# Attention: how an item's inverse row sums reach the head rows before its output is scaled

### What does this kernel compute?

```python
# branch A
p = jnp.exp(s - m)
w = p / (p.sum(axis=-1, keepdims=True) + jnp.exp(sk - m))
return jnp.einsum('bnkgqs,bnskd->bnqkgd', w.astype(v.dtype), v)
# branch B
w = jax.nn.softmax(s, axis=-1)
return jnp.einsum('bhqs,bshd->bqhd', w.astype(v.dtype), v)
```

### What was edited?

`spread` was two fp32 products, each with one column of `row_inv`, broadcast along 64 columns, as weights and the identity as moving operand. Now VectorE writes both columns, each repeated 64 times, into a new tile `wide_inv` (68 x 128), and TensorE transposes that tile once. The tile has two buffers; VectorE waits for the reciprocal before the copy and, from item 2 on, for the transposition two items earlier.

```diff
+        wide_inv, nxt = tensor("wide_inv", [ROWS, 2, 2, HD], nxt)
...
             def spread(i):
-                pe.wait_ge(inv_done, i + 1)
+                pe.wait_ge(inv_done, 2 * (i + 1))
                 if i:
                     pe.wait_ge(o_done, i)
                 col = 256 * (i % 2) + INV_COL
-                for h in range(2):
-                    mm = pe.matmul(psum[HD * h:HD * (h + 1), PV_BANK, col:col + ROWS],
-                                   row_inv[:, i % 2, h:h + 1].to_broadcast([ROWS, HD]), ident[0:ROWS, 0:ROWS], start=True, stop=True)
-                mm.then_inc(spread_full, 1)
+                pe.transpose(psum[:, PV_BANK, col:col + ROWS], wide_inv[:, i % 2, :, :].rearrange("p h n -> p (h n)"),
+                             ident[0:ROWS, 0:ROWS]).then_inc(spread_full, 1)
...
             def inverses(i):
                 dve.wait_ge(exp_done, 2 * i + 2)
                 dve.reciprocal(row_inv[:, i % 2, :], row_sum[:, i % 2, :]).then_inc(inv_done, 1)
+                dve.wait_ge(inv_done, 2 * i + 1)
+                if i >= 2:
+                    dve.wait_ge(spread_full, i - 1)
+                dve.tensor_copy(wide_inv[:, i % 2, :, :],
+                                row_inv[:, i % 2, :].rearrange("p (h n) -> p h n", n=1).to_broadcast([ROWS, 2, HD])).then_inc(inv_done, 1)
```

### What does the profiler show before the change?

One profiled execution on the slowest core, in us unless ns is written; L12 is line 12 of the kernel. 1 busy time (PEld: TensorE's weight loads), 2 busy tenths in 40 slices (PEclk: granted clock), 3 DMA queues, 4 the chain that ended last, 5 costly groups with the idle time before them and its releaser, 6 DMA issues.

```text
span 1071.0 us, 15302 instructions; the slowest of 8 cores (1065.7 to 1071.0 us)
## 1 busy us (share of the span) xinstructions
PE 1059.3 (99%) x6012; PEld 888.9 (83%) x6012; DVE 672.7 (63%) x991; ACT 388.1 (36%) x607; POOL 267.7 (25%) x215
## 2 busy tenths in 40 slices
PE   8999999999999999999999999999999999999998
PEld 6688888888888888888888888778887769999998
DVE  4798637667575765687777776856785874333213
ACT  5543333433434344331244446513225454200002
POOL 0014232322313223004133344503042770100000
PEclk9999999999999999999999999999999999999999
DMA  8112321542344254796266552113757545888883
GB/s 267 61 40 79 118 79 42 175 138 97 120 147 131 76 177 138 240 306 220 98 192 195 173 168 85 59 64 121 196 186 213 177 150 166 283 282 283 273 286 126
DMA packets 70399, 172.14 MB, mean 161 GB/s; under 512 B 6836, under 2 KB 26364, under 8 KB 67428
## 3 DMA queue, kind: packets, MB, share of 16 engines
q1 hardware_dynamic: 69424, 168.66, 48.8%
q10 hardware_dynamic: 904, 2.51, 0.8%
HBM read 141.79 MB, written 30.47 MB: 161 GB/s over the span
## 4 chain that ended last, share of the span: by engine, by line
PE 84%; DVE 7%; issue 1%; ACT 1%; DVEq 0%; ACTq 0%
PE psum L634 60%; PE psum L834 15%; DVE head_root L1913 3%; PE psum L960 3%; PE psum L901 1%; PE psum L931 1%; PE psum L915 1%; PE psum L966 1%; PE psum L806 1%; PE psum L1019 1%; DVE k_t L1915 1%; DVE k_t L1929 1%; DVE h L1549 1%; DVE k_t L1889 0%; ACT head_root L1354 0%
## 5 line engine op out<-in xcount | busy, mean ns | idle before, releaser
L634 PE MATMUL psum<-h,up_hi 128*128 128x512 f32 x616 | 190.3, 389 | 0.0
L634 PE MATMUL psum<-h,gate_hi 128*128 128x512 f32 x560 | 172.5, 389 | 0.2 <-DVE silu_gate L1645 0.2
L634 PE MATMUL psum<-operand,unit_hi 128*128 128x512 f32 x448 | 138.4, 390 | 0.1
L634 PEld LDWEIGHTS psum<-h,up_hi 128*128 128x128 f32 x616 | 115.5, 188 | 24.8 <-DVE h L1507 0.9
L634 PEld LDWEIGHTS psum<-h,gate_hi 128*128 128x128 f32 x560 | 105.0, 188 | 22.5 <-issue 0.6
L1748 DVE SCALAR_TENSOR_TENSOR x<-psum,x 128x512 f32<-128x512 f32 x144 | 97.6, 687 | 36.7 <-PE psum L634 26.3
L634 PE MATMUL psum<-h,up_lo 128*128 128x512 f32 x304 | 118.3, 389 | 0.0
L634 PE MATMUL psum<-h,gate_lo 128*128 128x512 f32 x280 | 108.9, 389 | 0.0
L634 PEld LDWEIGHTS psum<-operand,unit_hi 128*128 128x128 f32 x448 | 83.7, 188 | 18.5 <-issue 0.9
L634 PE MATMUL psum<-operand,unit_lo 128*128 128x512 f32 x224 | 87.2, 389 | 0.0
L834 PE MATMUL psum<-h_own,plain 128*128 128x136 f32 x608 | 75.3, 279 | 0.0
(11 more groups left out here) (285 smaller groups left out, 2115.1 us busy)
## 6 DMA issues: line engine op xcount, KB each, us to landing
plain<-plain_units SPq DMA_DIRECT2D x64, 512.0 KB, 5.0
w_raw<-plain_units SPq DMA_DIRECT2D x29, 512.0 KB, 5.0
operand<-hidden_parts SPq DMA_DIRECT2D x12, 1024.0 KB, 7.6
up_raw<-ffn_units SPq DMA_DIRECT2D x22, 512.0 KB, 4.8
gate_raw<-ffn_units SPq DMA_DIRECT2D x20, 512.0 KB, 4.5
hidden_differences<-t_rows SPq DMA_DIRECT2D x8, 1024.0 KB, 7.7
operand_raw<-hidden_differences SPq DMA_DIRECT2D x16, 512.0 KB, 6.0
unit_raw<-ffn_units SPq DMA_DIRECT2D x64, 128.0 KB, 4.0
```

The lines of the kernel that those rows point to most:

```text
L634: mm = pe.matmul(out, w, m, start=first and n == 0, stop=last and n == 2, skip_group_check=onto)
```

### How long did it take before?

| what | before |
| --- | --- |
| time, median of 3 executions | 1074.92 us |
| executions | 1069.73, 1074.92, 1237.41 us |
| time of the profiled execution | 1072.77 us |
| its span (slowest core; all cores) | 1071.0 us (1065.7 to 1071.0 us) |
| granted TensorE clock, mean of each core | 0.995 to 1.000 |
| busy, whole span | PE 99%, DVE 63%, ACT 36%, POOL 25% |
| attention, 811 to 903 us: PE, DVE, ACT, POOL busy | 90.06, 58.15, 46.57, 45.67 us of 92.00 us |

### What happened to the run time?

The edit hardly moved the run time (+0.23%).

| | before | after |
| --- | --- | --- |
| median of 22 executions each, us | 1071.45 | 1074.65 |
| ratio to before, 95% interval | | 1.0023 [1.0015, 1.0032] |
| profiled execution, span of the slowest core, us | 1071.0 | 1072.9 |
| mean of the eight cores' spans in it, us | 1068.3 | 1068.5 |

The changed kernel is slower, by 0.23%, 2.5 us.

A forecast was written before the change was run, and what follows sets the result against it. TensorE's own work was taken to set an item's time, except where VectorE comes late. -3.2 (TensorE) + 1.8 (paced items) + 0.25 (last item) gave about -1.2 us: 1071.3 us from about 1072.5, range 1067.5 to 1076.0 us.

The forecast's parts named there:

- TensorE loses about 0.2 us an item: Attention, 16 items: the spreading products' 0.27 us goes, one transposition of 0.08 us comes; 3.2 us less over 16.
- The copy fits in the slack and costs nothing: Plain items: 0.94 us from reciprocal to products, less 0.15 us of reciprocal, hides a copy of 0.2 to 0.3 us.
- +1.8 us in the items that VectorE paces: About four branch B items: each loses its 0.2 us gain and pays about 0.25 us for the copy.
- the strongest way to end slower: VectorE paces all nine items with late norms: 9 x 0.45 us + 0.25 us against 3.2 us, +1.1 us, 1073.6 us.
- the nearest shape: The 128x136 copy out of PSUM at 294 ns, from which the new copy was estimated at 0.2 to 0.3 us.

### Why was the prediction wrong?

The forecast was 1.2 us faster, 1071.3 us from a level of 1072.5 us. The change made the kernel 0.23% slower (ratio 1.0023 [1.0015, 1.0032], medians 1071.45 and 1074.65 us). The time lies within the range that was given, the direction was missed.

**The main cause.** VectorE's new copy of the inverse row sums, from SBUF to SBUF, does not run while GpSimd has one of its bias sums under way. Alone it takes 0.22 us; issued during a sum of 2.35 us it ends with the sum and takes up to 2.23 us, and TensorE, which needs it for the transposition, waits: 6.3 us in attention on the slowest core, 2.6 to 6.3 us over the eight, where the slowest core had waited 0.6 us for the inverses before. With the reciprocal's output, the copy's input, moved to PSUM and the sums left whole, every copy took 0.29 us and the kernel ran at 1069.2 us, 2.1 us faster than before and 4.9 us faster than with the copy within SBUF (ratios 0.9977 and 1.0023). With GpSimd's branch B sums cut from 1024 to 8 columns, which leaves out that branch's mask, and the copy left in SBUF, the changed kernel was 5.5 us faster than the kernel before with the same cut (1065.54 against 1071.02 us). The Trainium skill, page "SBUF — State Buffer", section "Who interferes with whom", states this rule of an exclusive pair of ports; these two runs and the lengths of the copies agree with it.

**"TensorE loses about 0.2 us an item": right in kind, too small.** The prediction took the pair of spreading products at 0.27 us, from the chain of waits, and one transposition at 0.08 us. In items of branch A that nothing disturbed the period fell from 4.41 to 4.07 us, 0.34 us. The products in four records also cost time at their seams: from the last turns to the next fill it took 0.60 us, and 0.30 us with one record. The transposition without the copy, both heads scaled by the first head's inverse, made the kernel 3.3 us faster (1067.98 against 1071.3 us); the prediction's terms came to 3.2 us less 0.2 us on four paced items, 2.4 us.

**"The copy fits in the slack and costs nothing" in plain items: the step that failed.** In items that VectorE does not pace, the copy's whole time was put at nothing. The slack between reciprocal and products was read rightly, about 0.8 us, and an undisturbed copy does take 0.22 us, as estimated. But its length was taken from a copy out of PSUM, which GpSimd does not hold. Beside GpSimd's sums it took up to 2.23 us, far over the slack, in plain items too (1.75 us in one of branch A). With the copy added to the kernel before, TensorE waiting for it but nothing reading it, the kernel was 6.5 us slower (1077.76 us); the prediction had 1.25 us for the copy's time, 0.25 us in each of four paced items and in the last one.

**"+1.8 us in the items that VectorE paces".** This was four times a lost gain of 0.2 us and a copy of 0.25 us. For a copy that nothing holds, the 1.25 us of copies in all is not contradicted: with the copy from PSUM the kernel was 1.2 us slower than with none (1069.2 against 1067.98 us by the medians, though the intervals of the two ratios overlap). It was the wrong term to look at. So was the strongest way to end slower that the prediction had, VectorE pacing all nine items with late norms, 1073.6 us: it gave nearly the time, by luck, since the copy out of PSUM stands in the same place and is longer when nothing holds it, and with it the kernel was faster than before.

**A second price.** Behind a wait of 1.93 us, TensorE's granted clock was 0.50 for about 3 us, and a fill (`fill`, work of other projections) and a product with the values (`weigh`) took 2.12 and 1.80 us in place of 1.19 and 1.17 us, 1.6 us more. Six of eight cores show a mean below 1.00 in attention, none did before. Held copies are not the only thing that a fall follows: with the copy out of PSUM two cores show one, with no copy one core, and with the copy alone seven; on one core of the run with the copy out of PSUM a fill took 2.12 us behind a wait of 1.66 us for VectorE's copy of the fill bank. On the slowest core of the changed kernel the fall stands behind a wait for a held copy; what the falls cost beside the waits no run shows.

**The sign was in the trace of before.** The timeline of the kernel before has the copy of two sinks (branch A's extra logits), from SBUF to SBUF, once in quiet and once beside a sum that had begun at 835.80 us:

```profile
831.62 0.15 DVE L1964 COPY probs<-neg_sink 68x2 f32<-68x2 f32 x1
...
835.80 2.35 POOL L2130 TENSOR_TENSOR added<-f_keys,mask_b_t 68x1024 f32<-68x1024 f32 x1 [11.53 <-DMA mask_b_t<-mask_b]
...
836.04 2.13 DVE L1964 COPY probs<-neg_sink 68x2 f32<-68x2 f32 x1
```

A copy that takes 0.15 us in quiet does not need 2.13 us for its work. The groups by shape had it too: six such copies at 554 ns in the mean. The prediction went by a mean of the nearest shape, and didn't ask where that shape's operands lay, nor what GpSimd did meanwhile (45.67 of 92 us busy).

### What carries over to other kernels?

Before adding a VectorE copy within SBUF to a chain that TensorE waits for, look up what GpSimd has under way at that time, and compare the shortest and the longest instance of such an operation in the trace: if they differ by the length of a GpSimd instruction, price it with that. Where GpSimd's work can't move, feeding the copy from PSUM may do; here it turned +0.23% into -0.23%. And split a change that trades one engine's work for another's into its halves: here the transposition alone gave -3.3 us and the copy alone +6.5 us, which says more than the +3.2 us of both (by the medians).

### What did the runs show of the hardware?

- A copy of 68x128 values from SBUF to SBUF: 222 ns in quiet, up to 2234 ns when issued during a GpSimd sum. The same copy out of PSUM: 286 to 289 ns on all eight cores, whatever GpSimd did. It is slower alone and faster here.
- A VectorE operation on more than one SBUF tensor is held too: the scaling of `k_t` (128x128) took 0.35 us in quiet and 2.14 us beside a sum before, and 0.35 to 0.36 us in the mean once the branch B sums were short. VectorE's reciprocal of 68x2 values from SBUF to SBUF took 0.15 us beside a sum as in quiet.
- TensorE's fp32 product of 68x64 weights and 68 columns shows as two records, a transposition of 68x128 as one; from the start of the work ahead of it to the start of the work behind it the pair of products took 0.60 us, the transposition 0.30 us.
- GpSimd's sums cut short, without the change, brought only 0.13%, though the scaling of `k_t` was no longer held. With the change's copy in the kernel the same cut brought 0.83% (ratios 1.0023 and 0.9940): what a held operation costs depends on who waits for it.
